# Idle products on TensorE, an earlier GT stage, and the DeltaNet inverses cut differently around the chunks

## The chip, the cores and the metric

The kernel runs on one core of one Trainium2 chip. The metric is the device time of one execution in microseconds. Engines: TensorE (PE), VectorE (DVE), ScalarE (ACT), GpSimd (POOL) and SyncE (SP, which issues most DMAs).

## What is computed

Two layers of a hybrid backbone over 512 latent and 256 context tokens, width 1024. Layer 0 mixes by a gated DeltaNet in both directions (8 heads of 64) and by grouped attention, layer 1 by neighbourhood attention; each layer ends in 16 expert-choice experts. All is float32. The change lies mostly in layer 0's DeltaNet:

```python
def delta_rule_chunked(q, k, v, log_a, beta, s0):
    gam = jnp.exp(jnp.where(tri, g[..., :, None] - g[..., None, :], -jnp.inf))
    kb = kc * bc[..., None]
    m = jnp.where(strict, jnp.einsum('nbhid,nbhjd->nbhij', kb, kc) * gam, 0.0)
    t_mat = m + jnp.eye(L, dtype=m.dtype)
    sol = lax.linalg.triangular_solve(t_mat, rhs, left_side=True, lower=True, unit_diagonal=True)
    u, w = sol[..., :dv], sol[..., dv:]
    a_qk = jnp.einsum('nbhid,nbhjd->nbhij', qc, kc) * gam
    def step(s, inp):
        v_new = u_i - jnp.einsum('bhld,bhdv->bhlv', w_i, s)
        o_i = (jnp.einsum('bhld,bhdv->bhlv', q_i * jnp.exp(g_i)[..., None], s)
               + jnp.einsum('bhij,bhjv->bhiv', a_i, v_new))
        s = (s * jnp.exp(g_last)[..., None]
             + jnp.einsum('bhld,bhlv->bhdv', k_i * jnp.exp(g_last - g_i)[..., None], v_new))
        return s, o_i
```

## The kernel before

The program is written engine by engine. Each engine runs its own list in order and waits on counting semaphores; nothing reorders the lists.

**Chunks and groups.** The 6 tiles of 128 tokens give 12 chunks, (tile, direction), in the order `ORDER` (L1011). They fall into three rounds, `RUNS = [(0, 4), (4, 6), (6, 12)]`, each after one group of two tiles (`GROUPS`, L889), that is, four chunks s = 0 to 3, prepared for it. The lists are in `dn_pe` (L1314), `dn_act` (L1402), `dn_dve` (L1552), `dn_pool` (L1642) and `dn_sync` (L1706).

**Prep of a group** (`prep_pe`, L1172): TensorE turns both tiles (L1184), ScalarE copies the results (`turned_act`), TensorE forms the grams of each tile (t=0, then t=1, L1192). VectorE multiplies the grams with decays in place: four times RM (L1428), then four times EB (L1433), counted by `dn_rm` (`muls`, L1155). ScalarE packs the diagonal 32x32 blocks (`pack_act`, L1325). EB is written out to `attn_rows` by SyncE (L1718) and read back later for the chunk (L1735). `EBS[3]` and `GT` share one place (L1020, L1021), as do `EBS[0]` and `T64S[1]`.

**The inverse** (`Inverse`, L1435): on VectorE, one transpose (L1443), 31 steps of two dependent instructions (L1449, L1451), two transposes at the end (L1456, L1457; each counts `dn_v`). The inverse of group g+1 runs around the chunks of round g: `inverse.steps(24 if g == 0 else 27)` ahead of the chunks, then one step at each of the two hooks of a chunk (`between`, L1543 and L1547), the rest in `end`.

**Levels** (`levels_pe`, L1198; `levels_act`, L1359): the 32x32 inverses are joined to 128x128 ones in four stages, GT (L1212), V32 (L1228, L1230), G64 (L1243) and VAB (L1257, L1260). Between the stages ScalarE moves the results out of PSUM; for group 2 VectorE takes a part (`levels_dve`). ScalarE copies the diagonal blocks into T64 (L1367, L1369) before it waits for the write-out of `EBS[3]` and does the GT copies (L1375, L1376). VectorE zeroes two parts of T64 (`levels_zero_dve`).

**A chunk** (`chunks_pe`, L1280; `chunks_dve`, L1537): TensorE: KS and QS (L1274, L1277), X (L1294), then KS and QS of the next chunk, SM (L1304) and AV (L1310). VectorE: R (L1496, L1498, L1501), a hook, VN and the decay of S (L1510 or L1512, L1515), R of the next chunk, a hook, the sum of S (L1523) and the output (L1526 to L1535). After chunk 11 TensorE goes on with the output products (L1845).

**Elsewhere.** `norm_pe` (L411) turns the normalised rows of layer 1; `turn_tokens(0)` (L2379) turns the first gathered token rows of the experts.

Of the kernel before, what the change touches and what calls it, by code (L numbers as in the profile page):

```python
# [12 lines left out]
P = 128  # L13
# [129 lines left out]
def build(nc, t, out):  # L143

    ctx = ExitStack()
    with ctx:
# [260 lines left out]

        def norm_pe(pe, n, tiles, xn, ctx_too):
            runs, tiles0, ctx0 = before(n)
            pe.wait_ge(xn_ok, tiles0 + len(tiles))  # L410
            for k in range(KT):  # L411
                if k >= 2:
                    pe.wait_ge(am_ok, KT * runs + k - 1)
                    if ctx_too:
                        pe.wait_ge(ac_ok, ctx0 + k - 1)
                for tt in tiles:
                    bank, col = (2 * (k % 2) + 1, tt * P) if tt < CT else (2 * (k % 2), (tt - CT) * P)
                    tr = pe.transpose(ps[:, bank, col:col + P], xn[:, tt, cols(k)], IDENT)
                tr.then_inc(tr_ok, 1)
# [595 lines left out]
        def heads(first, n=P):  # L1015
# [4 lines left out]
        GT = region(19288, 1024, "p (t n) -> p t n", t=2)  # L1020
# [3 lines left out]
        T64S = [H[:, 0:2, 0:512].rearrange("p t (h n) -> p t h n", h=8)] + [  # L1024
            region(first, 1024, "p (t h n) -> p t h n", t=2, h=8) for first in (4096, 8192)]
# [15 lines left out]
        def RM(g):  # L1041
            return RMS[g % 2]
# [61 lines left out]
        def g64(g, s):  # L1104

            if g < 2 or s < 2:
                at = H[:, (2 if g < 2 else 3) + s, 0:512]
            else:
                at = region(4096 + 512 * (s - 2), 512)
            return at.rearrange("p (h n) -> p h n", h=8)  # L1110
# [44 lines left out]
        def muls(g, s):  # L1155

            return 8 * g + 4 + s + 1
# [14 lines left out]
        def prep_pe(pe, g):  # L1172
            pe.wait_ge(dn_qk, 2 * (g + 1))
# [24 lines left out]
        def levels_pe(pe, g, beside=None):  # L1198
            rm, t64 = RM(g), T64S[g]
            pe.wait_ge(dn_v, 3 * g + 2)  # L1200
            if g < 2:
                pe.wait_ge(dn_rm, muls(g + 1, 1))
            else:
                pe.wait_ge(dn_ok, RUNS[1][1])
            for t_ in range(2):
# [8 lines left out]
                mm.then_inc(dn_lp, 1)  # L1214
            for t_ in range(2):
# [64 lines left out]
        def chunks_pe(pe, lo, hi):  # L1280
# [7 lines left out]
            for i in range(lo, hi):  # L1288
# [25 lines left out]
        def dn_pe(pe):  # L1314
# [3 lines left out]
            chunks_pe(pe, *RUNS[0])  # L1318
            prep_pe(pe, 2)
# [5 lines left out]
        def pack_act(act, g):  # L1325
            for s in range(4):
                act.wait_ge(dn_rm, muls(g, s) - 4)
# [31 lines left out]
        def levels_act(act, g):  # L1359
            t64 = T64S[g]  # L1360
            act.wait_ge(dn_v, 3 * g + 2)
            if g == 1:
                act.wait_ge(tile_out[0], spilled(0, 3))
# [6 lines left out]
            if g < 2:  # L1370
                act.wait_ge(tile_out[3], spilled(3, g + 2))
            for t_ in range(2):
                act.wait_ge(dn_lp, lp(GT_, g, t_))
                if g < 2:
                    nc.scalar.activation(GT[96:128, t_, :], ps[96:128, LBANK[t_][1], :], ACT.Copy, scale=-1.0)  # L1375
                nc.scalar.activation(GT[32:64, t_, :], ps[32:64, LBANK[t_][0], :], ACT.Copy, scale=-1.0).then_inc(dn_la, 1)  # L1376
            act.wait_ge(dn_zero, g // 2 + 1)
            for t_ in range(2):
# [7 lines left out]
                nc.scalar.copy(w[32:64, 1, t_, :, 0:32], pair_psum(slice(32, 64), LBANK[t_][0], 1)).then_inc(dn_la, 1)  # L1386
            for t_ in range(2):
# [32 lines left out]
        def prep_dve(dve, g, step):  # L1420
            for s in range(4):
                n = 4 * g + s
                if s % 2 == 0:
                    dve.wait_ge(dn_t, 4 * g + s // 2 + 3)
                if s == 0:
                    dve.wait_ge(rm_in[g % 2], 64 * (g // 2 + 1) + (IN_B if g == 1 else 0))
                r = RM(g)[:, s].rearrange("p (b e) n -> p b e n", e=2)
                nc.vector.tensor_tensor(r, gram_view(s // 2, 0), r, ALU.mult).then_inc(dn_rm, 1)  # L1428
            for s in range(4):
                n = 4 * g + s  # L1430
                dve.wait_ge(row_land[n % 4], 16 * (g + 1))
                e = EB(n).rearrange("p (b e) n -> p b e n", e=2)
                nc.vector.tensor_tensor(e, gram_view(s // 2, 1), e, ALU.mult).then_inc(dn_rm, 1)  # L1433
# [118 lines left out]
        def dn_dve(dve, step):  # L1552
# [3 lines left out]
            for g in range(2):  # L1556
# [3 lines left out]
                inverse.steps(24 if g == 0 else 27)  # L1560
                chunks_dve(dve, g, step, inverse, 1)
# [775 lines left out]
        def moe_pe(pe, l, u0):  # L2337
# [41 lines left out]
            def turn_tokens(p):  # L2379
                if l == 1 and p > 0:  # L2380
# [6 lines left out]
                    return  # L2387
                pe.wait_ge(mp["got"], 16 * (NPAIR * l + p + 1))
# [753 lines left out]
```

## Time and profile before

| | |
|---|---|
| median of 3 runs | 2321.91 us (2320.74 to 2329.42) |
| profiled execution | 2332.07 us |
| its span | 2330.3 us, mean granted TensorE clock 0.939 |
| TensorE busy | 2120.3 us (91%) |
| VectorE busy | 761.3 us (33%) |
| ScalarE busy | 436.6 us (19%) |
| DeltaNet stage | about 455 to 720 us of the span |
| experts | about 845 to 1390 and 1850 to 2310 us |

Times of rows are microseconds from the start of the span. The granted clock is a share of 2.4 GHz: 1.00 is 2.4 and 0.50 is 1.2 GHz. TensorE's busy time counts overlapping products once; its ends are modelled.

### The profile page before, as it was taken

The numbers are of one execution on the slowest core, as the hardware profiler recorded it, in microseconds if no ns is written. First come the engines' busy times: TensorE is split into PE (matmuls) and PEld (weight loads), VectorE is DVE, ScalarE is ACT, GpSimd is POOL, SyncE is SP. The second block draws the span as 40 slices with busy tenths as digits, with TensorE's granted clock in tenths as the row PEclk, the third lists the DMA queues.
The fourth block names the chain that finished last, engine by engine and source line by source line (L and its number), as shares of the span: only waits on it lengthen the run. The fifth ranks groups of instructions, "written<-read, shape, count | busy, mean of one in ns | idle before, by whom it ended". The sixth has DMA issues, their size and how long they took to land.

```text
span 2330.3 us, 32849 instructions
## 1 busy us (share of the span) xinstructions
PE 2120.3 (91%) x13898; PEld 1081.6 (46%) x13898; DVE 761.3 (33%) x1424; ACT 436.6 (19%) x961; POOL 163.1 (7%) x139
## 2 busy tenths in 40 slices
PE   5998999838789969999999988999999599999997
PEld 3544666528785423333333334554674244444442
DVE  2143535588775331101101123000772411111213
ACT  2213446532321110000000012000561000000001
POOL 0000005310110001001111000000000000000000
PEclk9999999967679979999999999999999799999999
DMA  7219765442126169999999982110314499999996
GB/s 292 71 42 355 257 199 201 162 155 100 67 76 222 64 261 364 397 404 399 397 391 398 405 332 76 55 45 0 114 42 185 172 402 420 420 421 420 420 421 273
DMA packets 120156, 576.50 MB, mean 247 GB/s; under 512 B 13984, under 2 KB 26784, under 8 KB 72528
## 3 DMA queue, kind: packets, MB, share of 16 engines
q1 hardware_dynamic: 111904, 546.94, 59.6%
q0 software_dynamic: 7168, 23.83, 3.5%
q10 hardware_dynamic: 944, 3.67, 0.4%
q8 instruction: 112, 1.84, 0.3%
q14 instruction: 28, 0.23, 0.0%
HBM read 537.85 MB, written 34.96 MB: 246 GB/s over the span
## 4 chain that ended last, share of the span: by engine, by line
PE 78%; DMA 10%; DVE 8%; issue 2%; ACT 2%; SPq 0%; DVEq 0%; POOLq 0%; ACTq 0%
PE ps L2354 23%; PE ps L2366 5%; PE ps L510 5%; DMA work_sb<-expert_w_up 4%; PE ps L1845 4%; PE ps L938 4%; PE ps L2723 3%; PE ps L1886 2%; PE ps L2695 2%; PE ps L2704 2%; PE ps L2384 2%; PE ps L2404 2%; DMA ring_sb<-expert_w_up 2%; DMA ring_sb<-ada_w 2%; PE ps L937 2%
## 5 line engine op out<-in xcount | busy, mean ns | idle before, releaser
L2354 PE MATMUL ps<-work_sb 128*32 128x512 f32 (+1 forms) x2416 | 424.5, 597 | 7.9 <-DMA work_sb<-expert_w_up 5.4
L2354 PE MATMUL ps<-ring_sb,work_sb 128*32 128x512 f32 (+1 forms) x1984 | 285.5, 599 | 11.1 <-DMA ring_sb<-expert_w_up 4.5
L2354 PEld LDWEIGHTS ps<-work_sb 128*32 128x32 f32 (+1 forms) x2416 | 128.2, 120 | 219.3 <-issue 216.2
L2354 PEld LDWEIGHTS ps<-ring_sb,work_sb 128*32 128x32 f32 (+1 forms) x1984 | 81.8, 117 | 188.6 <-issue 179.3
L2545 DVE TENSOR_TENSOR work_sb<-ps,work_sb 128x512 f32<-128x512 f32 x32 | 20.6, 685 | 434.1 <-PE ps L2366 329.3
L2476 ACT ACTIVATE work_sb<-ps 128x1024 f32<-128x1024 f32 x16 | 16.4, 1024 | 513.0 <-PE ps L2366 294.2
L510 PE MATMUL ps<-ring_sb,work_sb 128*128 128x512 f32 (+1 forms) x288 | 109.3, 542 | 0.9 <-DVE work_sb L405 0.9
L2366 PE MATMUL ps<-ring_sb,work_sb 128*32 128x512 f32 x768 | 101.0, 597 | 0.0
L2366 PE MATMUL ps<-work_sb 128*32 128x512 f32 x768 | 100.6, 592 | 0.0
L938 PE MATMUL ps<-work_sb,ring_sb 128*128 128x512 f32 x192 | 98.0, 592 | 0.0
L2564 DVE SCALAR_TENSOR_TENSOR work_sb<-ps,work_sb,gates_sb 128x1024 f32<-128x1024 f32 x16 | 20.5, 1283 | 232.8 <-PE ps L2366 124.8
L2486 ACT COPY work_sb<-ps 128x512 f32<-128x512 f32 x32 | 17.3, 589 | 404.2 <-PE ps L2442 404.2
L1845 PE MATMUL ps<-ring_sb,work_sb 128*128 128x512 f32 x192 | 87.3, 608 | 0.0
L246 PE MATMUL ps<-ring_sb,sT_sb 128*32 128x512 f32 x384 | 55.4, 675 | 30.9 <-DMA ring_sb<-ada_w 29.1
L510 PEld LDWEIGHTS ps<-ring_sb,work_sb 128*128 128x128 f32 x288 | 55.6, 194 | 52.5 <-issue 46.4
L2505 DVE TENSOR_TENSOR h_sb<-ps,h_sb 128x512 f32<-128x512 f32 x64 | 42.4, 687 | 100.0 <-PE ps L2404 100.0
L2723 PE MATMUL ps<-ring_sb,work_sb 128*128 128x512 f32 x160 | 68.8, 592 | 0.0
L2495 DVE TENSOR_SCALAR work_sb<-ps,scaleT_sb,modT_sb 128x128 f32<-128x128 f32 x128 | 42.2, 402 | 77.6 <-PE ps L2384 65.0
L2704 PE MATMUL ps<-work_sb,ring_sb 128*128 128x512 f32 x128 | 65.3, 592 | 0.0
L796 DVE TENSOR_REDUCE work_sb<-ps 128x1 f32<-128x768 f32 (+1 forms) x48 | 35.2, 774 | 78.2 <-PE ps L720 78.2
L2404 PE MATMUL ps<-work_sb 128*128 128x512 f32 x128 | 58.9, 604 | 1.5 <-DVE work_sb L2564 1.5
L1886 PE MATMUL ps<-ring_sb,work_sb 128*128 128x512 f32 x128 | 56.7, 595 | 1.7 <-DVE work_sb L2843 1.7
(430 smaller groups left out, 3007.2 us busy)
## 6 DMA issues: line engine op xcount, KB each, us to landing
work_sb<-expert_w_down SPq DMA_DIRECT2D x70, 1024.0 KB, 14.7
work_sb<-expert_w_gate SPq DMA_DIRECT2D x68, 1024.0 KB, 10.9
work_sb<-expert_w_up SPq DMA_DIRECT2D x68, 1024.0 KB, 14.8
ring_sb<-expert_w_gate SPq DMA_DIRECT2D x52, 1024.0 KB, 8.9
ring_sb<-expert_w_up SPq DMA_DIRECT2D x50, 1024.0 KB, 11.9
ring_sb<-expert_w_down SPq DMA_DIRECT2D x50, 1024.0 KB, 15.2
ring_sb<-ada_w SPq DMA_DIRECT2D x96, 512.0 KB, 5.8
ring_sb<-wout SPq DMA_DIRECT2D x16, 512.0 KB, 6.1
```

What stands on the lines that cost most here:

```text
L246: mm = pe.matmul(ps[32 * q:32 * q + 32, bank, :], sT[:, k, :], w[:, a * 512:(a + 1) * 512], start=(k == 0), stop=(k == KT - 1))
L510: mm = pe.matmul(ps[:, j % 4, 0:N], A[:, k, tok_cols(tt):tok_cols(tt) + P], w[:, (k % 2) * N:(k % 2 + 1) * N], start=(k == 0), stop=(k == ...
L937: pe.matmul(ps[:, b + 1, 0:CTX], w[:, k, :], A[:, k, 0:CTX], start=(k == 0), stop=(k == KT - 1))
L938: mm = pe.matmul(ps[:, b, :], w[:, k, :], A[:, k, LO:LO + LAT], start=(k == 0), stop=(k == KT - 1))
L1845: mm = pe.matmul(ps[:, EVEN_BANKS[j % 4], :], YT[:, tt, k, :], w[:, half * 512:half * 512 + 512], start=(k == 0), stop=(k == KT - 1))
L1886: mm = pe.matmul(ps[:, 4 + j % 4, :], c(k), w[:, half * 512:half * 512 + 512], start=(k == 0), stop=(k == KT - 1))
L2354: mm = pe.matmul(ps[g:g + wide, bank + n, :], lat_src[:, k, g:g + wide], us[e][:, n * 512:(n + 1) * 512], start=(k == 0), stop=(k == KT - 1))
L2366: mm = pe.matmul(ps[g:g + 32, bank_c, :], ctx_src(k, e), us[e][:, n * 512:(n + 1) * 512], start=(k == 0), stop=(k == KT - 1))
L2384: mm = pe.matmul(ps[:, k // 4, k % 4 * P:(k % 4 + 1) * P], XM[:, CT + j, cols(k)], TAKE[:, p % 2, j, :], start=(j == 0), stop=(j == LT - 1))
L2404: pe.matmul(ps[:, 4 + g % 4, :], ONEHOT[:, j * P:(j + 1) * P], YL[l][:, half * 512:half * 512 + 512], start=True, stop=True).then_inc(h_mm, 1)
L2704: mm = pe.matmul(ps[:, b, :], w[:, k, :], AO[:, k, LO:LO + LAT], start=(k == 0), stop=(k == KT - 1))
L2723: mm = pe.matmul(ps[:, 2 * (i % 2) + side, :], AO[:, k, v_cols(m):v_cols(m) + P], w, start=(k == 0), stop=(k == KT - 1))
```

## The change

It does five things.

1. **Idle products**: `spin_pe` issues products of the identity with itself, 128x512, into a bank that is free, with no wait and no reader: 7 ahead of layer 1's turning, 16 ahead of prep 0, 8 and 3 between the grams of the two tiles in prep 1 and 2 (in prep 1 after `dn_v` has reached 1), 6 ahead of and 2 behind GT of group 2, 2 behind X of the last chunk of each round, 2 ahead of prep 2, 6 ahead of the first expert's tokens.
2. **Order of the decays**: RM and EB of tile t=0, then RM and EB of t=1. The waits on `dn_rm` follow.
3. **GT and T64 elsewhere**: GT of groups 0 and 1 and T64 of group 1 move to other places, so the waits for the write-outs ahead of them go or move behind. ScalarE does the GT copies first and the T64 copies after them. SyncE no longer waits for V32 ahead of one load.
4. **Steps**: 15 and 24 instead of 24 and 27 ahead of the chunks, two per hook instead of one.
5. For group 2, TensorE waits for chunk 5's output ahead of its 6 idle products, and then for the inverse.

```diff
+        def spin_pe(pe, bank, count):
+            for _ in range(count):
+                pe.matmul(ps[:, bank, :].rearrange("p (r n) -> p r n", r=4), IDENT,
+                          bc(IDENT.unsqueeze(1), [P, 4, P]), start=True, stop=True)
...
+            if n == "n1_1":
+                spin_pe(pe, 4, 7)
             pe.wait_ge(xn_ok, tiles0 + len(tiles))
...
-        GT = region(19288, 1024, "p (t n) -> p t n", t=2)
+        GTS = [H[:, 2:4, 0:512], H[:, 2:4, 0:512], region(19288, 1024, "p (t n) -> p t n", t=2)]
...
-        T64S = [H[:, 0:2, 0:512].rearrange("p t (h n) -> p t h n", h=8)] + [
-            region(first, 1024, "p (t h n) -> p t h n", t=2, h=8) for first in (4096, 8192)]
+        T64S = [H[:, first:first + 2, 0:512].rearrange("p t (h n) -> p t h n", h=8) for first in (0, 4)] + [
+            region(8192, 1024, "p (t h n) -> p t h n", t=2, h=8)]
...
-            if g < 2 or s < 2:
+            if g == 0 or s < 2:
                 at = H[:, (2 if g < 2 else 3) + s, 0:512]
...
-            return 8 * g + 4 + s + 1
+            return 8 * g + 4 * (s // 2) + s % 2 + 3
...
         def prep_pe(pe, g):
+            if g == 0:
+                spin_pe(pe, 0, 16)
             pe.wait_ge(dn_qk, 2 * (g + 1))
...
             for t_, tt in enumerate(GROUPS[g]):
+                if t_ == 1 and g > 0:
+                    if g == 1:
+                        pe.wait_ge(dn_v, 1)
+                    spin_pe(pe, 3, 8 if g == 1 else 3)
                 pe.wait_ge(dn_kt, 2 * g + t_ + 1)
...
         def levels_pe(pe, g, beside=None):
-            rm, t64 = RM(g), T64S[g]
+            rm, t64, GT = RM(g), T64S[g], GTS[g]
+            if g == 2:
+                pe.wait_ge(dn_ok, RUNS[1][1])
+                spin_pe(pe, 0, 6)
             pe.wait_ge(dn_v, 3 * g + 2)
             if g < 2:
                 pe.wait_ge(dn_rm, muls(g + 1, 1))
-            else:
-                pe.wait_ge(dn_ok, RUNS[1][1])
...
+            if g == 2:
+                spin_pe(pe, 0, 2)
...
                 if i + 1 < hi:
                     chunk_first_pe(pe, i + 1)
+                else:
+                    spin_pe(pe, 0, 2)
                 pe.wait_ge(dn_cd, cd("vn", i))
...
             chunks_pe(pe, *RUNS[0])
+            spin_pe(pe, 0, 2)
             prep_pe(pe, 2)
...
-                act.wait_ge(dn_rm, muls(g, s) - 4)
+                act.wait_ge(dn_rm, muls(g, s) - 2)
...
         def levels_act(act, g):
-            t64 = T64S[g]
-            act.wait_ge(dn_v, 3 * g + 2)
-            if g == 1:
-                act.wait_ge(tile_out[0], spilled(0, 3))
+            t64, GT = T64S[g], GTS[g]
+            if g == 2:
+                act.wait_ge(tile_out[3], spilled(3, 3))
+            for t_ in range(2):
+                act.wait_ge(dn_lp, lp(GT_, g, t_))
+                if g < 2:
+                    nc.scalar.activation(GT[96:128, t_, :], ps[96:128, LBANK[t_][1], :], ACT.Copy, scale=-1.0)
+                nc.scalar.activation(GT[32:64, t_, :], ps[32:64, LBANK[t_][0], :], ACT.Copy, scale=-1.0).then_inc(dn_la, 1)
+            act.wait_ge(dn_v, 3 * g + (3 if g == 1 else 2))
...
-            if g < 2:
-                act.wait_ge(tile_out[3], spilled(3, g + 2))
-            for t_ in range(2):
-                act.wait_ge(dn_lp, lp(GT_, g, t_))
...
+            if g == 1:
+                act.wait_ge(tile_out[0], spilled(0, 3))
             for t_ in range(2):
                 for d in range(2 if g < 2 else 1):
                     act.wait_ge(dn_lp, lp(G64_, g, t_, d))
...
-                inverse.steps(24 if g == 0 else 27)
-                chunks_dve(dve, g, step, inverse, 1)
+                inverse.steps(15 if g == 0 else 24)
+                chunks_dve(dve, g, step, inverse, 2)
...
-                if n == 11:
-                    sp.wait_ge(dn_lp, lp(V32_, 0, 1))
                 sp.dma_start(EB(n), mask_rows[n].rearrange("p (h n) -> p h n", h=8)).then_inc(row_land[n % 4], 16)
...
+                if l == 0 and p == 0:
+                    spin_pe(pe, TOKEN_BANK[0], 6)
                 pe.wait_ge(mp["got"], 16 * (NPAIR * l + p + 1))
```

The decays of a tile are now issued as

```python
                for s in (2 * t_, 2 * t_ + 1):
                    r = RM(g)[:, s].rearrange("p (b e) n -> p b e n", e=2)
                    nc.vector.tensor_tensor(r, gram_view(t_, 0), r, ALU.mult).then_inc(dn_rm, 1)
                for s in (2 * t_, 2 * t_ + 1):
                    n = 4 * g + s
                    dve.wait_ge(row_land[n % 4], 16 * (g + 1))
                    e = EB(n).rearrange("p (b e) n -> p b e n", e=2)
                    nc.vector.tensor_tensor(e, gram_view(t_, 1), e, ALU.mult).then_inc(dn_rm, 1)
```

## Rows read from the trace of the kernel before

**Rows 1.** Stretches: span, busy (instructions) PE, PEld, DVE, ACT, POOL; clock; DMA.

```profile
492.00:546.00 54.00, 22.88 (x463) 22.45 (x464) 47.12 (x101) 19.91 (x44) 7.81 (x12) 0.50 0.35 128
546.50:570.00 23.50, 21.34 (x185) 20.84 (x184) 21.05 (x39) 0.00 (x0) 2.11 (x2) 1.00 0.18 59
...
710.50:720.00 9.50, 9.24 (x29) 6.97 (x30) 5.80 (x11) 0.60 (x2) 1.34 (x2) 0.50 0.43 151
```

**Rows 2.** Chain that ended last, 430 to 870 us: start, us, what.

```profile
519.28 5.04 DMA attn_rows<-work_sb
529.71 6.77 PE ps L1243 x61
...
603.58 2.12 issue
...
733.88 6.87 PE ps L1845 x16
```

**Rows 3.** VectorE's timeline: start, us, engine, line, operation, count, [idle before <-releaser].

```profile
472.14 4.62 DVE L1428 TENSOR_TENSOR work_sb<-ps,work_sb 128x1024 f32<-128x1024 f32 x4 [4.58 <-PE ps L1192]
...
506.56 1.97 DVE L1456 STREAM_TRANSPOSE work_sb<-work_sb 128x1024 f32<-128x1024 f32 x1
...
510.11 4.62 DVE L1428 TENSOR_TENSOR ring_sb<-ps,ring_sb 128x1024 f32<-128x1024 f32 x4
...
522.39 0.20 DVE L1449 TENSOR_TENSOR work_sb<-work_sb 128x31 f32<-128x31 f32 x1
...
533.63 0.42 DVE L1449 TENSOR_TENSOR work_sb<-work_sb 128x256 f32<-128x256 f32 x1
...
545.04 0.69 DVE L1496 TENSOR_TENSOR work_sb<-ps,work_sb 128x512 f32<-128x512 f32 x1 [3.60 <-PE ps L1274]
...
548.62 0.69 DVE L1510 TENSOR_TENSOR work_sb<-ps,work_sb 128x512 f32<-128x512 f32 x1 [1.53 <-PE ps L1294]
...
573.50 0.85 DVE L1523 TENSOR_TENSOR work_sb<-work_sb,ps 64x256 f32<-64x256 f32 x2 [1.64 <-PE ps L1304]
...
576.81 0.69 DVE L1534 TENSOR_TENSOR work_sb<-ps,work_sb 128x512 f32<-128x512 f32 x1 [1.73 <-PE ps L1310]
...
584.95 4.62 DVE L1428 TENSOR_TENSOR work_sb<-ps,work_sb 128x1024 f32<-128x1024 f32 x4 [2.93 <-PE ps L1192]
...
621.58 0.69 DVE L1496 TENSOR_TENSOR work_sb<-ps,work_sb 128x512 f32<-128x512 f32 x1 [3.17 <-PE ps L1274]
```

**Rows 4.** TensorE's timeline.

```profile
459.62 2.79 PE L926 MATMUL ps<-base_sb,work_sb 128*128 128x128 f32 x12 [4.68 <-ACT work_sb L969]
465.39 3.65 PE L1184 MATMUL ps<-base_sb,work_sb 128*128 128x128 f32 x16 [2.98 <-DVE work_sb L1000]
...
573.19 3.51 PE L1310 MATMUL ps<-work_sb,h_sb 128*128 128x64 f32 x16
...
710.76 2.08 PE L1304 MATMUL ps<-work_sb 128*128 128x128 f32 x8 [3.13 <-DVE work_sb L1512]
```

**Rows 5.** ScalarE's timeline.

```profile
511.37 6.61 ACT L1330 COPY h_sb<-ring_sb 32x256 f32<-32x256 f32 x16 [26.96 <-DVE ring_sb L1428]
...
524.35 0.59 ACT L1375 ACTIVATE work_sb<-ps 32x512 f32<-32x512 f32 x1 [3.84 <-DMA attn_rows<-work_sb]
...
527.63 0.36 ACT L1381 COPY ring_sb<-ps 32x256 f32<-32x256 f32 x1 [0.88 <-PE ps L1230]
```

**Rows 6.** Stretch of G64 and VAB in round 0, columns as in rows 1.

```profile
529.70:542.80 13.10, 12.45 (x128) 12.26 (x128) 10.85 (x27) 6.65 (x14) 0.00 (x0) 0.50 0.48 176
```

**Rows 7.** Timelines of VectorE and TensorE at the first tokens and at layer 1's norm.

```profile
837.24 0.17 DVE L2266 TENSOR_SCALAR work_sb<-ps 64x16 uint32<-64x16 f32 x1
...
841.37 1.96 PE L2390 MATMUL ps<-base_sb,work_sb 128*128 128x128 f32 x8 [6.11 <-DMA work_sb<-xm_rows,work_sb]
...
1405.71 5.12 PE L418 MATMUL ps<-base_sb,work_sb 128*128 128x128 f32 x24 [4.88 <-DVE work_sb L393]
```

**Rows 8.** Stretch at the start of layer 0's experts, columns as in rows 1.

```profile
840.00:850.00 10.00, 8.32 (x44) 3.89 (x48) 2.64 (x8) 3.76 (x9) 1.86 (x2) 0.50 0.34 110
```

More of the change, by code:

```diff
@@ L1369, in levels_act @@
                 nc.scalar.copy(t64[r, :, :, 32 * b:32 * b + 32], diag(VUP, 1)[r])
-            if g < 2:
-                act.wait_ge(tile_out[3], spilled(3, g + 2))
-            for t_ in range(2):
-                act.wait_ge(dn_lp, lp(GT_, g, t_))
-                if g < 2:
-                    nc.scalar.activation(GT[96:128, t_, :], ps[96:128, LBANK[t_][1], :], ACT.Copy, scale=-1.0)
-                nc.scalar.activation(GT[32:64, t_, :], ps[32:64, LBANK[t_][0], :], ACT.Copy, scale=-1.0).then_inc(dn_la, 1)
             act.wait_ge(dn_zero, g // 2 + 1)
@@ L1420, in prep_dve @@
         def prep_dve(dve, g, step):
[L1421 to L1425, printed above, removed]
-                    dve.wait_ge(rm_in[g % 2], 64 * (g // 2 + 1) + (IN_B if g == 1 else 0))
[L1427 to L1433, printed above, removed]
+            for t_ in range(2):
+                dve.wait_ge(dn_t, 4 * g + t_ + 3)
+                if t_ == 0:
+                    dve.wait_ge(rm_in[g % 2], 64 * (g // 2 + 1) + (IN_B if g == 1 else 0))
+                for s in (2 * t_, 2 * t_ + 1):
+                    r = RM(g)[:, s].rearrange("p (b e) n -> p b e n", e=2)
+                    nc.vector.tensor_tensor(r, gram_view(t_, 0), r, ALU.mult).then_inc(dn_rm, 1)
+                for s in (2 * t_, 2 * t_ + 1):
+                    n = 4 * g + s
+                    dve.wait_ge(row_land[n % 4], 16 * (g + 1))
+                    e = EB(n).rearrange("p (b e) n -> p b e n", e=2)
+                    nc.vector.tensor_tensor(e, gram_view(t_, 1), e, ALU.mult).then_inc(dn_rm, 1)
         class Inverse:
@@ L1459, in levels_zero_dve @@
         def levels_zero_dve(dve, g):
-            if g == 1:
-                dve.wait_ge(tile_out[0], spilled(0, 3))
             nc.vector.memset(T64S[g][0:32, :, :, 32:64], 0.0)
@@ L1465, in levels_dve @@
         def levels_dve(dve, stage):
-            g, t64 = 2, T64S[2]
+            g, t64, GT = 2, T64S[2], GTS[2]
+            if stage == GT_:
+                dve.wait_ge(tile_out[3], spilled(3, 3))
             w = WX[:, w_slots(g):w_slots(g) + 4].rearrange("p (t d) h n -> p d t h n", d=2)
```

## The prediction

> **What bounds the kernel now.** The stretch table comes first: the change touches only the DeltaNet stage (455 to 720 us of the span) and three places where TensorE resumes after a pause. Look at the clock column beside TensorE's busy time: between 492 and 546 us TensorE works 22.9 of 54 us at a granted clock of 0.50 (1.2 GHz), VectorE 47.1; from 546.5 to 570 the clock is 1.00 (2.4 GHz) and VectorE works 21.1 of 23.5 us; from 710.5 to 720 it is 0.50 again with TensorE busy 9.2 of 9.5 us [rows 1]. Second, the chain of waits: before each round of levels it runs through the DMA that writes attention rows away (5.0 us), because GT lies where EBS[3] lay; then 6.8 us of G64 products; in the second round also 2.1 us in which TensorE's queue simply stood [rows 2]. Third, VectorE's timeline: its idle time is 4.6 us ahead of the first decays, 3.6 us at the first chunk, 1.5 us in it, 1.6 and 1.7 us in chunk 3, and 3.2 us ahead of chunk 4 [rows 3]. So levels are bound by the chain DMA, ScalarE, TensorE; chunks 0 to 3 are bound by VectorE.
>
> **Idle products in front of prep 0.** One 128x512 product takes 6.87/16 = 0.43 us at full clock [rows 2], so 0.86 at half. TensorE is free at 459.62 + 2.79 = 462.4 and the first transpose now starts at 465.39 [rows 4]; 16 products do not fit into 3.0 us. The clock came back 3.4 to 3.7 us after products of full width began at 542.8 [rows 1, 6], and 8.6 us after 841.4 [rows 7, 8]. Counted from 459.6, it returns at 463.0 to 468.2, so 0.6 to 5.8 us of the products are slow and they end at 462.4 + 6.9 + half of that, 469.6 to 472.2. I take 470.3. Then 8 transposes (0.9, half of 3.65/2 [rows 4]), two ScalarE copies (1.1) and 16 grams at full clock (1.8) make 3.9 us: VectorE starts its decays at 474.2, not 472.14 [rows 3], **+2.1** (+1.4 to +4.0). This is on the path: VectorE then works without a gap to the end of the inverse.
>
> **Idle products inside prep 1.** They wait for the first transpose of the inverse (506.56 + 1.97 = 508.5 [rows 3], now 510.6). 8 of them, at first at half clock: 4.3 to 6.9 us, I take 6.0, then 16 grams, 1.8. Gram t=1 is ready 7.8 us after dn_v 1. VectorE needs it after four multiplications of 4.62/4 = 1.15 us that begin at 510.11, 1.65 us after dn_v 1 [rows 3]: at 6.25 us. So **VectorE waits 1.6 us** (0 to 3).
>
> **Reordered decays, GT and T64 moved (round 0).** The wait for the DMA goes; what is late next is ScalarE. RM s=3 is ready at 510.11 + 2.1 + 4.6 + 1.6 + 2.3 = 520.7. Then, all on ScalarE: the last 4 of the packing copies (6.61/16 each, 1.7), 4 GT copies (2.4), the 4 t64 copies that used to hide in the DMA wait (2.5), 6 V32 copies (2.1) [rows 5]. Sum 529.4 to 529.8, against G64's 529.71 today [rows 2]. **Gain 0**: without the two delays it would be 3.6.
>
> **15 and 24 steps (round 0).** VectorE, 3.7 us late (2.1 + 1.6), starts its steps at 526.1 instead of 522.39; 15 steps take 533.63 - 522.39 = 11.2 us [rows 3] and end at 537.3. The first chunk's R still comes at 545, since G64 to KS keeps its length: level products left the clock at 0.50 although TensorE was busy 12.45 of 13.1 us [rows 6]. VectorE idles 7.7 us, and steps 16 to 24 (545.04 - 3.60 - 533.63 = 7.8 us [rows 3]) move into chunks that VectorE bounds. Of these, 1.1 us fit into the 1.53 us wait in chunk 0 and 0.9 into the 1.64 us in chunk 3. Net **+5.8** at the end of chunk 3.
>
> **Idle products in chunk 3 and ahead of prep 2.** TensorE waits for vn there and the clock fell: AV took 3.51 us, and SM, as in chunk 11, 2.08 [rows 4]; at full clock half. Two products (0.9 us) lie in that wait (3.13 us in chunk 11, longer now in chunk 3) and cost nothing. If the clock stays up, SM and AV no longer hold VectorE: -2.3 (its 1.73 us wait for AV and part of that for SM), and prep 2's transposes and grams take 3.9 instead of 6.6 us: -2.7. Sum of round 0 where it stays up: 5.8 - 2.3 - 2.7 = **+0.8**; where it doesn't, +5.8 to +7. I hold the first a little likelier, since the pause is cut by half.
>
> **Round 1.** Same reorder with slack: 3 idle products lie in 4.6 us of decays. Gram t=0 was there at 584.95, R came at 621.58 [rows 3], G64 15.3 us before it as in round 0: 21.4 us. Now four decays and RM s=2, 3 (6.9), packing (2.2), GT (2.4), then the zeroed T64, ready 12.3 us after the gram, t64 (2.5) and V32 (2.0): 16.8 us. **-4.6**, of which 2.1 is the queue's stall [rows 2], now beside ScalarE's copies. VectorE's 24 steps end within 1 us of the first R, so the 3.17 us of idle time [rows 3] is used; 7 steps in 4 hooks instead of 4 in 4 add 2.1 us, all into waits for TensorE. Running sum -3.8 (or +1.4).
>
> **Round 2.** GT copies go ahead of t64 on ScalarE: G64 1.2 to 2 us earlier, **-1.5**. Six products after chunk 5 end before VectorE's two transposes (3.8 us) do.
>
> **Tail.** Two products between X and SM of chunk 11. Today SM starts at half clock after 3.1 us idle [rows 4]. If the clock holds, SM and AV take 2.6 us less and the first 4 us of the output products 1.9 less: -4.5; if not, 0. I take **-1.5**, a third.
>
> **Layer 1's norm and the experts.** 7 products of 0.43 fit into 4.88 us of idle time; the first 6 transposes (1.3 of the 5.12 us) and what they hold up gain 0.6 to 1.2 [rows 7]: **-1.2**. Six products ahead of the first tokens start at 837.24 + 0.17 = 837.4, cold, and end at 841.7 to 842.7, where the rows land at 841.37 [rows 7]: up to 1.3 late, against up to 2.6 won from a stretch of 10 us at clock 0.50 [rows 8]. -2 to +1, I take **-1**. No later stage loses it: TensorE stays busy with the experts.
>
> **Sum** -3.8 - 1.5 - 1.5 - 1.2 - 1 = -9 with the clock up in chunk 3, -3.8 without; between them I take -6. The profiled execution took 2332.07 us (span 2330.3), 10.2 above the median of 2321.91: it would become 2326, the median **2316 us**.
>
> By the Trainium skill (TensorE: Matmul & The Clock Gate, What's actually happening) the chip "sets K/N based on how busy the PE has been recently". Taken at its word, round 0's levels should have regained full clock, and rows 6 say they didn't; by it the sum would be that of the first rival.
>
> **Rivals.** (1) The idle products carry the full clock into the level products. From 529.8 to R, 15.3 us would become 7.7, so R comes at 537.5, just where the 15 steps end: -7.6; round 1 stays with VectorE's steps; round 2 gains 6. With the -9 above: about -22, 2300 us. For: the matching times; against: rows 6, and pauses of 3 us and more remain ahead of V32. Chance 0.15. (2) The clock isn't held anywhere (idle products too few after the pauses): -3.8 without the 3.7 of tail, norm and experts: 0, 2322 us. Chance 0.22. (3) Slower: TensorE's queue is in order, so at half clock the 16 products cost 13.8 us and prep 0 begins at 476.2, 10.8 late; prep 1's cost 2.5 more, and longer chunks (9.5 instead of 7 us) let the clock fall in chunks 1 to 3, 1 to 2 us each. With round 1 and later gains: +8 to +15, 2334 us. It decides from about 5 us of further delay in prep 0. Against: full-width products did bring the clock back each time. Chance 0.08. (4) The change is right as told: 0.55.
>
> **How the numbers follow.** 0.5% of 2322 is 11.6 us, about what this kernel's measurements tell from none. Faster by more: rival 1 (0.15) and the case where every clock term comes in (-9, -3 more in the tail, -1 more in the experts: 0.12). Slower by more: half of rival 3 and 0.03 for what the sum has missed. Range 2301 to 2330: below lies the far half of rival 1, above rival 3.
>
> **What would show it.** In the changed profile: VectorE's first decay near +2 (clock 1.00 in prep 0); a wait of 1 to 3 us ahead of RM s=2 of group 1, its releaser the grams; ScalarE without a DMA wait ahead of GT; G64 of round 0 where it was; VectorE idle some 7 us ahead of the first R; no idle time in chunks 0 to 2 and each chunk 2 us longer; clock 1.00 from 571 to prep 2 and after chunk 11. It is wrong if the level products run at clock 1.00 (rival 1), if the 16 products take over 9 us (rival 3), or if VectorE still waits in chunks 1 and 2, for then the moved steps cost less than 5.8 us.

## The result

The changed kernel is slower. On one chip its median is 2334.43 us (20 runs, 2325.48 to 2342.79) against 2325.18 of the kernel before (20 runs); the ratio is 1.0035, 95% interval 1.0024 to 1.0047, so +8.1 us (+5.6 to +10.9; the ratio is that of the means, the medians lie 9.3 us apart). Timed again on another chip: 2335.63 against 2326.91, 1.0035 (1.0021 to 1.0049). The forecast was 2316, 6 us below the 2321.91 that three runs of the kernel before had given; 3.3 us of the distance to 2334.43 are that base, which twenty runs put at 2325.18. Medians of the kernel before differ by up to 3.3 us between the chips used here, so each ratio below is to the kernel before on the same chip. The profiled execution took 2335.36 us, span 2333.6, clock 0.959.

TensorE's timeline after (start, us, engine, line, operation, count, [idle before <-releaser]). L410 is the idle products, L933 the conv's transposes, L1193 and L1205 the transposes and grams of prep 0 and 1, L1226 GT:

```profile
457.00 2.61 PE L933 MATMUL ps<-base_sb,work_sb 128*128 128x128 f32 x12 [4.68 <-ACT work_sb L976]
459.40 14.68 PE L410 MATMUL ps<-base_sb 128*128 128x512 f32 x32
473.93 1.91 PE L1193 MATMUL ps<-base_sb,work_sb 128*128 128x128 f32 x16
476.22 3.73 PE L1205 MATMUL ps<-work_sb 64*128 64x256 f32 x32 [0.38 <-ACT work_sb L1369]
...
514.84 9.19 PE L410 MATMUL ps<-base_sb 128*128 128x512 f32 x16 [22.35 <-DVE work_sb L1474]
523.95 2.00 PE L1205 MATMUL ps<-work_sb 64*128 64x256 f32 x16
525.88 2.21 PE L1226 MATMUL ps<-work_sb 32*32 32x32 f32 x128
```

They answer to [rows 4]. Read the counts: `spin_pe(pe, 0, 16)` left 32 instructions, the 8 in prep 1 left 16. All idle products of 455 to 720 us are 43 calls (16, 8, 3, 6, 2, three times 2, 2), and their group has 86 instructions; the output products are 96 calls in both kernels (12 halves of 8 blocks) and 192 instructions. Groups of the kernel after, the first of that stretch, the second of the page (busy us, mean ns of one | idle before):

```profile
L410 PE MATMUL ps<-base_sb 128*128 128x512 f32 x86 | 41.9, 635 | 23.2 <-DVE work_sb L1474 22.4 <-DVE h_sb L1550 0.9
```

```profile
L1861 PE MATMUL ps<-ring_sb,work_sb 128*128 128x512 f32 x192 | 85.0, 595 | 0.0
```

So **a float32 product of 512 columns is two instructions**, and a transpose is one. The 16 instructions of [rows 2]'s last row are 8 calls: a product costs 6.87 / 8 = 0.86 us at full clock, not 0.43. The idle products of prep 0 took 14.3 us up to the first transpose at 473.93, although the granted clock was 0.95. VectorE (L1446 is RM, L1514 R, L1528 VN, L1541 the sum of S, L1552 the output):

```profile
478.25 2.35 DVE L1446 TENSOR_TENSOR work_sb<-ps,work_sb 128x1024 f32<-128x1024 f32 x2 [13.31 <-PE ps L1205]
...
526.00 2.35 DVE L1446 TENSOR_TENSOR ring_sb<-ps,ring_sb 128x1024 f32<-128x1024 f32 x2 [4.99 <-PE ps L1205]
...
552.92 0.69 DVE L1514 TENSOR_TENSOR work_sb<-ps,work_sb 128x512 f32<-128x512 f32 x1 [7.88 <-PE ps L1290]
558.17 0.69 DVE L1528 TENSOR_TENSOR work_sb<-ps,work_sb 128x512 f32<-128x512 f32 x1 [2.12 <-PE ps L1310]
...
589.16 0.85 DVE L1541 TENSOR_TENSOR work_sb<-work_sb,ps 64x256 f32<-64x256 f32 x2 [0.55 <-PE ps L1322]
...
591.73 0.69 DVE L1552 TENSOR_TENSOR work_sb<-ps,work_sb 128x512 f32<-128x512 f32 x1 [0.99 <-PE ps L1328]
...
597.64 2.36 DVE L1446 TENSOR_TENSOR work_sb<-ps,work_sb 128x1024 f32<-128x1024 f32 x2 [0.64 <-PE ps L1205]
```

4.58 us of idle time ahead of the first decay in [rows 3] are now 13.31, and a wait of 4.99 for the second tile's grams is new. Both stand in the chain that ended last (start, us, what):

```profile
459.61 14.47 PE ps L410 x32
...
476.22 2.01 PE ps L1205 x16
...
514.84 9.19 PE ps L410 x16
...
537.59 6.77 PE ps L1259 x61
```

Work that computes nothing stands in this chain for 23.7 us; not all of it is lost, since TensorE had pauses there before. The last line is G64, as long as in [rows 2], 7.9 us later in the span and 10.5 later counted from the conv's last transposes.

The table follows the loss. Times are us from the start of the conv's last transposes (L926 [rows 4], L933 after), since everything ahead of them moves by some us from one execution to the next. Points: first decay; R of chunk 0; DO of chunk 3 (the product that leads to its output); first decay of group 2; R of chunk 4; R of chunk 6; first output product; first expert product. Two profiles of one kernel are given as such.

| | decay | R 0 | DO 3 | decay g2 | R 4 | R 6 | out | experts |
|---|---|---|---|---|---|---|---|---|
| before | 12.5 | 85.4 | 114.8 | 125.3 | 162.0 | 209.6 | 256.3 | 385.2 |
| before again (f1) | 11.3 | 84.2 | 113.5 | 123.8 | 160.7 | 208.2 | 254.9 | 383.5 |
| changed | 21.3 | 95.9 | 133.0 | 140.6 | 173.8 | 217.7 | 260.5 | 389.1 |
| changed again (c2) | 21.2 | 95.8 | 132.9 | 140.5 | 173.6 | 217.8 | 260.6 | 390.8 |
| b3: before + 16 | 21.1 | 94.0 | 123.5 | 134.3 | 171.8 | 216.0 | 260.9 | 389.5 |
| a1: no idle products | 12.1 | 81.7 | 115.9 | 125.6 | 158.5 | 205.3 | 252.1 | 381.1 |
| b1: that, old steps | 12.1 | 83.1 | 113.5 | 124.3 | 159.3 | 205.7 | 250.4 | 378.4 |
| a2: changed, old steps | 21.0 | 97.0 | 127.2 | 134.0 | 169.2 | 216.0 | 258.8 | 388.0 |
| a4: changed, no tokens' 6, no norm's 7 | 20.9 | 95.2 | 131.9 | 138.6 | 171.6 | 219.0 | 261.8 | 389.1 |
| a3: 3 and 2 | 10.5 | 80.6 | 115.5 | 125.2 | 158.3 | 203.0 | 245.7 | 375.3 |
| c1: 3 and 8 | 10.1 | 85.2 | 119.5 | 127.0 | 160.1 | 203.9 | 246.7 | 375.4 |
| d1: a3, no tokens' 6 | 10.1 | 80.0 | 114.9 | 124.6 | 157.7 | 204.7 | 249.1 | 376.0 |
| d2: d1, 24 and 24 steps | 10.3 | 81.7 | 112.2 | 119.0 | 152.1 | 198.6 | 243.0 | 369.7 |
| d3: a3, old steps | 10.1 | 81.4 | 111.9 | 118.7 | 153.9 | 200.3 | 243.1 | 371.8 |

Against the mean of the two before, the changed kernel is 9.3 us late at the first decay, 11.1 at R 0, 18.9 at DO 3, and then gains: 16.0, 12.4, 8.9, 5.0 at the first output product, 5.6 at the experts. How far a single trace bears: a3 and d1 run the same instructions up to 810 us and differ by 3.4 at `out`. And from the first expert product to the first product that adds the experts' results back, the fourteen profiles give 541 to 550 us without a pattern by kernel: the first profile after shows 548.0 against 543.8 before, its repetition 543.2. The 2.5 us between 5.6 here and the 8.1 of all runs are within the latter's interval.

### The profile page after: what moved, and what is told of

It is laid out like the page before. It is cut to its first block, busy times and chain, and to the rows that moved or that the text cites. A ratio compares the mean times of both kernels' runs of the same rounds, so it can differ in the third digit from the quotient of the medians.

```text
span 2333.6 us, 33069 instructions
## 1 busy us (share of the span) xinstructions
PE 2145.4 (92%) x14010; PEld 1083.7 (46%) x14010; DVE 764.1 (33%) x1424; ACT 436.6 (19%) x961; POOL 163.3 (7%) x139
## 4 chain that ended last, share of the span: by engine, by line
PE 78%; DMA 9%; DVE 8%; ACT 2%; issue 2%; SPq 0%; DVEq 0%; POOLq 0%; ACTq 0%
PE ps L2370 23%; PE ps L2382 5%; PE ps L517 5%; DMA work_sb<-expert_w_up 5%; PE ps L1861 4%; PE ps L945 4%; PE ps L2741 3%; PE ps L1902 2%; PE ps L2713 2%; PE ps L2722 2%; PE ps L2400 2%; PE ps L2422 2%; PE ps L410 2%; DMA ring_sb<-ada_w 2%; PE ps L944 2%
## 5 line engine op out<-in xcount | busy, mean ns | idle before, releaser
L1861 PE MATMUL ps<-ring_sb,work_sb 128*128 128x512 f32 x192 | 85.0, 595 | 0.0
L410 PE MATMUL ps<-base_sb 128*128 128x512 f32 x112 | 54.9, 640 | 25.5 <-DVE work_sb L1474 22.4
L2741 PE MATMUL ps<-ring_sb,work_sb 128*128 128x512 f32 x160 | 68.8, 592 | 0.0
## 6 DMA issues: line engine op xcount, KB each, us to landing
work_sb<-expert_w_up SPq DMA_DIRECT2D x68, 1024.0 KB, 15.2
ring_sb<-expert_w_up SPq DMA_DIRECT2D x50, 1024.0 KB, 12.6
```

The source lines that it names most:

```text
L410: pe.matmul(ps[:, bank, :].rearrange("p (r n) -> p r n", r=4), IDENT, bc(IDENT.unsqueeze(1), [P, 4, P]), start=True, stop=True)
L1861: mm = pe.matmul(ps[:, EVEN_BANKS[j % 4], :], YT[:, tt, k, :], w[:, half * 512:half * 512 + 512], start=(k == 0), stop=(k == KT - 1))
L2741: mm = pe.matmul(ps[:, 2 * (i % 2) + side, :], AO[:, k, v_cols(m):v_cols(m) + P], w, start=(k == 0), stop=(k == KT - 1))
```

## The experiments

**Theory T**: the idle products cost twice what the forecast said and stand in TensorE's queue ahead of prep 0 and prep 1's second grams. **R1**: the loss is the new cut of the steps. **R2**: it is the idle products at the tokens and what the experts' loads make of it.

**a1**, no idle products (they are no part of what is computed):

```diff
-            if g == 0:
-                spin_pe(pe, 0, 16)
...
-                    spin_pe(pe, 3, 8 if g == 1 else 3)
```

and all others likewise.

> The changed kernel without any idle products (they are no part of what is computed), all else as changed. Theory T (a float32 product is two matmul instructions in the rows, so an idle product costs 0.86 us at full and 1.72 us at half clock; 16 of them hold prep 0 up by 8.7 us and 8 hold prep 1 up by 5): from the last conv transposes to VectorE's first decay 15.2 us as in the kernel before (21.3 to 24 with the 16), no 5.0 us of idle time between the fourth and the fifth decay of group 1; what the idle products give back later (chunk 3, round 2, tail, tokens) is lost. Sum: 4 to 10 us below the changed kernel, so within 4 us of the kernel before. Rival R1 (the loss comes from 15 and 24 steps with two per hook): stays 5 to 9 us above the kernel before. Rival R2 (the loss comes from the idle products of the tokens and of layer 1's norm, and from what they do to the experts' loads): falls by 3 to 5 us, all of it behind 830 us of the span.

Measured: ratio 0.999 (0.9975 to 1.0006), 10 us below the changed kernel's. The 15.2 us of the expectation were counted from another row; by the table's count it is 12.1 against 21.3, and no wait between the decays is left. All together the idle products lose. R1 and R2 fall as main causes: the new steps are still in, and the gain is there ahead of the tokens (8.4 us at `out`).

**a2**, the steps of before:

```diff
-                inverse.steps(15 if g == 0 else 24)
-                chunks_dve(dve, g, step, inverse, 2)
+                inverse.steps(24 if g == 0 else 27)
+                chunks_dve(dve, g, step, inverse, 1)
```

> The changed kernel with 24 and 27 steps of the inverses ahead of the chunks and one per hook, as before. T: round 0's first R stays where it is in the changed kernel, since VectorE idles 7.9 us ahead of it there and nine more steps take 7.8; the chunks of round 0 get back up to 5.8 us, of which round 1, bound by the inverse of group 2, keeps part: 2 to 6 us below the changed kernel, still 2 to 6 above the kernel before. R1: all of the loss goes, 8 us or more below the changed kernel, at or under the kernel before. R2: no change, within 2 us of the changed kernel.

Measured: 1.0014 (0.9997 to 1.0031), about 5 us below. VectorE has no idle time ahead of R of chunk 0 now, DO 3 comes 5.8 us earlier, `out` 1.7: as T had it. The steps carry part of the loss, the smaller one (the intervals of the two ratios overlap; the two traces carry it).

**a3**, fewer idle products:

```diff
-                spin_pe(pe, 0, 16)
+                spin_pe(pe, 0, 3)
...
-                    spin_pe(pe, 3, 8 if g == 1 else 3)
+                    spin_pe(pe, 3, 2 if g == 1 else 3)
```

> The changed kernel with 3 idle products instead of 16 ahead of prep 0 and 2 instead of 8 inside prep 1. T: 3 products take 5.2 us at half clock where 3.0 us of idle time stood, so VectorE's first decay is 1 to 3 us later than in the kernel before instead of 8.7; in prep 1 the wait between the decays falls from 5.0 to 0 to 1.5 us; 7 to 11 us below the changed kernel, so 0 to 3 us below the kernel before. R1: within 3 us of the changed kernel. R2: the same, within 3 us of the changed kernel.

Measured: 0.9963 (0.9946 to 0.9979), 2319.89 us: 8.6 below the kernel before, some 17 below the changed one. T expected 0 to 3 below the kernel before. Part of the difference shows at prep 0. TensorE's and VectorE's timelines of a3:

```profile
460.68 3.78 PE L410 MATMUL ps<-base_sb 128*128 128x512 f32 x6
464.29 1.91 PE L1193 MATMUL ps<-base_sb,work_sb 128*128 128x128 f32 x16
466.58 3.72 PE L1205 MATMUL ps<-work_sb 64*128 64x256 f32 x32 [0.38 <-ACT work_sb L1369]
```

```profile
468.62 2.36 DVE L1446 TENSOR_TENSOR work_sb<-ps,work_sb 128x1024 f32<-128x1024 f32 x2 [2.59 <-PE ps L1205]
...
511.73 2.36 DVE L1446 TENSOR_TENSOR ring_sb<-ps,ring_sb 128x1024 f32<-128x1024 f32 x2 [0.41 <-PE ps L1205]
```

Six instructions took 3.78 us, not 5.2, since the clock returned within them (0.50 from 456.0 to 462.5 us, 1.00 from 463.0), and the 16 transposes took 1.91 instead of 3.65 [rows 4]. VectorE's idle time fell from 4.58 to 2.59. Three idle products are worth some 2 us here (first decay at 10.1 to 10.5 in the five profiles that have them, 11.3 to 12.5 in the four without any), sixteen cost 9. The rest of the gain lies further on: beside a1, which has no idle product, a3 is 1.1 us earlier at R 0 and 6.4 at `out`, 4.1 of it between R 6 and `out`, where two idle products stand in the tail.

**a4**, without the 6 at the tokens and the 7 at layer 1's norm.

> The changed kernel without the 6 idle products ahead of the first tokens and the 7 ahead of layer 1's norm. T: token rows land at 841 and are turned 2.2 us earlier than in the changed kernel, at half clock again; first expert product within 1 us, layer 1's norm takes 0.6 to 1.2 us more. Sum within 2 us of the changed kernel. R2: the expert stage loses the 5 us that it gained over the kernel before, 4 to 6 us below the changed kernel. R1: within 2 us, as T.

Measured: 1.0011 (0.9994 to 1.0029), about 5.6 us below the changed kernel. T said within 2; R2's 4 to 6 came as a number, though the two intervals overlap, and R2's place for it, the experts, doesn't hold: they took 544.6 us, against 548.0 and 543.2 in the two profiles of the changed kernel. The trace doesn't carry 5.6 us either. TensorE after, at the first tokens:

```profile
836.83 6.89 PE L410 MATMUL ps<-base_sb 128*128 128x512 f32 x12 [2.25 <-issue]
843.55 1.11 PE L2408 MATMUL ps<-base_sb,work_sb 128*128 128x128 f32 x8
...
846.12 1.92 PE L2370 MATMUL ps<-ring_sb,work_sb 128*32 128x512 f32 x16 [0.36 <-DVE work_sb L2513]
```

Among the profiles with the tail's idle products, the tokens are turned 126.0 to 127.6 us after `out` where the 6 are in (6 profiles) and 123.3 to 123.9 where they are out (3). That is 3.1 us, of which the turning and what follows give 0.8 back (2.6 instead of 3.4 us to the first expert product): a loss of 2.3. At layer 1's norm it is a draw. After and before (L2436 and L2418 add the experts' results back, L425 and L418 turn the normalised rows):

```profile
1394.15 10.54 PE L2436 MATMUL ps<-work_sb 128*128 128x512 f32 x24 [2.24 <-DVE work_sb L2588]
1404.52 6.17 PE L410 MATMUL ps<-base_sb 128*128 128x512 f32 x14
1410.53 1.59 PE L425 MATMUL ps<-base_sb,work_sb 128*128 128x128 f32 x12
```

```profile
1388.60 12.23 PE L2418 MATMUL ps<-work_sb 128*128 128x512 f32 x24 [2.24 <-DVE work_sb L2570]
```

The 7 products took 6.17 us in a pause of 4.88 [rows 7]. The first transpose starts 5.8 us after the last adding product, in place of 4.9. The 24th ends 10.1 us after that product in all eight profiles with the 7, and 9.8 to 10.1 us after it in the six without: what the 7 hold up, the faster transposes give back.

**b1**, a1 with the steps of before: only the order of the decays and the places of GT and T64 are left.

> The changed kernel without any idle products and with the steps of before (24 and 27, one per hook): only the order of the decays and the new places of GT and T64 are left. T: the wait for the write-out of attention rows is gone and nothing holds prep up, so R of round 0 comes 2 to 4 us earlier than before (85.4 us after the last conv transposes) and the output products 4 to 6 earlier than before (256.3). Time 3 to 6 us below the kernel before, at or up to 3 us below the run with the new steps. Rival (what the forecast said: ScalarE takes the place of the DMA wait in round 0, so nothing is gained there, and 4.6 us in round 1): R of round 0 where it was, within 1 us.

Measured: 0.9986 (0.9971 to 1.0). `out` is 4.5 to 5.9 us earlier than in the two profiles of before, as T had it, R 0 1.1 to 2.3, where T had 2 to 4. ScalarE shows that the wait for the write-out [rows 5] is gone and ScalarE's own work stands in its place, from packing to GT without idle time:

```profile
509.60 3.30 ACT L1335 COPY h_sb<-ring_sb 32x256 f32<-32x256 f32 x8 [1.23 <-DVE ring_sb L1432]
512.92 0.59 ACT L1371 ACTIVATE h_sb<-ps 32x512 f32<-32x512 f32 x1
```

**b3**, the kernel before with the 16 ahead of prep 0:

```diff
         def prep_pe(pe, g):
+            if g == 0:
+                spin_pe(pe, 0, 16)
```

> The kernel before with nothing but the 16 idle products ahead of prep 0. T (0.86 us each at full, 1.72 at half clock, all of it in the way): first decay 21 us after the last conv transposes instead of 12.5, and since VectorE then works without a gap, the output products 7 to 9 us later, the kernel 6 to 9 us slower. Rival (0.43 us each, as the forecast had it): first decay 1.4 to 4 us later, the kernel 1 to 4 us slower.

Measured: 1.0034 (1.0021 to 1.0048), +7.9 us, first decay at 21.1:

```profile
458.75 14.56 PE L410 MATMUL ps<-base_sb 128*128 128x512 f32 x32
```

```profile
477.47 4.62 DVE L1435 TENSOR_TENSOR work_sb<-ps,work_sb 128x1024 f32<-128x1024 f32 x4 [13.18 <-PE ps L1199]
```

One call of `spin_pe`, added alone, costs as much as the whole change, whose other gains and losses about cancel. At 0.43 us each it would have been 1 to 4. At `out` only 4.6 to 6.0 of it are in the trace, less than the 7 to 9 expected: the clock stayed up from 672 to 712 us there, where it fell at 693 and 710 before. It fell at 686 in f1 and not at all from 659 to 699 in b1, which have no idle products either, so this is not the work of the 16.

**c1**, 3 ahead of prep 0, 8 left in prep 1.

> The changed kernel with 3 instead of 16 idle products ahead of prep 0, and 8 left inside prep 1. T: the two delays add up. First decay at 10.5 us as in the run with 3 and 2, then 4.6 to 5 us of idle time between the fourth and fifth decay of group 1 again, R of round 0 at 85 us, output products 3 to 5 us later than with 3 and 2 and 10 to 11 us earlier than in the changed kernel: 10 us below it. Rival (the delays overlap, so that the 8 alone cost nothing on the path): within 1.5 us of the run with 3 and 2.

Measured: 0.9973 (0.9956 to 0.9991), 2322.53 us, 13.1 below the changed kernel on the same chip. Hence the 16 alone are the main term. The 8 hold R 0 up by 4.7 us against a3, as expected:

```profile
512.57 2.36 DVE L1446 TENSOR_TENSOR ring_sb<-ps,ring_sb 128x1024 f32<-128x1024 f32 x2 [5.45 <-PE ps L1205]
```

At `out` only 1.0 is left and the medians don't tell it from none, so this expectation failed. Most of it comes back between DO 3 and group 2's first decay, 7.6 us in c1 and 9.7 in a3: the clock was at 0.50 from 571 to 574 us in c1 and from 572 to 578.5 in a3, where AV of chunk 3 held VectorE for 1.64 us and prep 2 for 2.12 (0.96 and 0.66 in c1). It repeats: d1, like a3 with 2, has 9.7 again, and both profiles of the changed kernel, with 8, have 7.6. Why the clock fell later or for longer in the one than in the other stays open.

**c2**, the changed kernel again.

> The changed kernel itself, timed beside the three others. Its profile shows what differs between two executions of one kernel. T: DeltaNet stage within 1 us of the first profile, and the length of layer 0's experts anywhere in the 541 to 548 us that six profiles gave, so that the 5 us lost there in the first profile are no effect of the change. R2: the experts take 547 to 549 us again.

Measured: above; stage within 0.2 us, experts 543.2. R2's 5 us are no effect of the change.

**d1**, a3 without the 6 at the tokens.

> The changed kernel with 3 idle products ahead of prep 0 and 2 inside prep 1, and without the 6 ahead of the first tokens. T: those 6 stand in front of the rows' landing: the first turning of tokens comes 107.7 to 108.4 us after the second group of output products where they are left out, 110.5 to 111.4 where they are there, of which 0.8 comes back in the turning. So 1 to 3 us below the run with 3 and 2: 9 to 12 us below the kernel before. Rival (the forecast's term: the 6 gain 1 us): 0 to 2 us above the run with 3 and 2.

Measured: 0.9961 (0.9947 to 0.9976), 2316.82 us, like a3. The two ratios differ by 0.0002. T had 1 to 3 us below a3; the 2.3 us of the traces are too few for these times to tell.

**d2**, d1 with `inverse.steps(24)` in both rounds and `chunks_dve(dve, g, step, inverse, g + 1)`.

> As the run with 3 and 2 and without the 6 of the tokens, but 24 steps ahead of the chunks in both rounds, one per hook in round 0, two in round 1. T: VectorE's idle time of 7.9 us ahead of R of round 0 takes the nine steps; R of round 0 at 80.6 to 82.5 us after the last conv transposes, end of chunk 3 2 to 4 us earlier than with 15 steps (115.5), of which 1 to 3 us are left at the output products (245.7 with 15). Time 1 to 3 us below the same kernel with 15 steps. Rival (the steps cost nothing, since round 1 waits for TensorE): output products within 0.5 us.

Measured: 0.9943 (0.9925 to 0.9962), 2311.0 us, 13 us below the kernel before (9 to 17), some 4 below d1, where 1 to 3 were expected, and the fastest here, though its interval overlaps those of d1 and d3. DO 3 is 2.7 to 3.3 us earlier than with 15 steps, `out` 2.7 to 6.1. VectorE's last step ends where R begins, with no idle time:

```profile
534.43 0.36 DVE L1469 TENSOR_TENSOR work_sb<-work_sb 128x192 f32<-128x192 f32 x1
534.82 0.69 DVE L1514 TENSOR_TENSOR work_sb<-ps,work_sb 128x512 f32<-128x512 f32 x1
```

**d3**, a3 with the steps of before.

> The changed kernel with 3 and 2 idle products and the steps of before (24 and 27, one per hook). T: as from the changed kernel to the same with the old steps, end of chunk 3 4 to 6 us earlier than with 15 and 24 (115.5 after the last conv transposes) less 1 to 2 us of a later R, output products 1.5 to 2 us earlier (245.7): about 2 us below the run with 3 and 2. R1 (15 and 24 with two per hook is where the loss was): 8 us or more below it.

Measured: 0.9953 (0.9937 to 0.9968): 2 us below a3, not 8 (the intervals overlap). DO 3 3.6 us earlier, `out` 2.6. That is what R1 is worth.

**f1**, the kernel before again.

> The kernel before itself, for a second profile. The medians say that the change costs 8 us, the pairs of profiles only 4 to 6 up to the first product of the experts (385.2 us after the last conv transposes before, 389.1 and 390.8 changed). T: the first profile of before, 10 us above its median, held 2 to 4 us of bad luck in this stretch (TensorE's clock fell at 693 us), so the second one has the first product of the experts 381 to 384 us after the conv transposes and the output products at 252 to 255. Rival (the missing 3 us lie behind 845 us, in the experts or later): 385 us again.

Measured: 383.5 and 254.9. The first profile of before was 1.4 to 1.7 us late there. The expectation's reason for it doesn't hold: f1 has the same short fall of the clock (686 to 689 us), and 1.2 us of the difference are there at the first decay, where the clock was at 1.00 for 3 us among the transposes in f1 (457.5 to 460.5) and at 0.50 from 458 to 471 in the first profile.

## Why the prediction was wrong, by its own steps

**The unit price of an idle product failed**, and with it the first term. "0.43 us" came from 6.87 us over the 16 instructions of one row of [rows 2], without asking how many calls these were; L1845's 192 instructions against 96 calls in the kernel would have told. By the Trainium skill (FP8 and Floating Point Precision, TensorE Precision Notes) a true float32 product makes four passes through the array; 512 columns at 2.4 GHz, four times, are an estimate of 0.85 us. The measured 0.86 agrees. Prep 0 was to be +2.1; it was +8.7 against [rows 3] and +9.3 against the mean of both profiles. The transposes and grams behind it did run at full clock, as forecast. At the first expert product the terms of the forecast make -7.8 with the clock up in chunk 3 (-3.8, -1.5, -1.5 and -1), and +5.6 came; 11.1 of these 13.4 us are there at R 0.

**Prep 1**: a wait of 1.6 us (0 to 3) was forecast, 4.99 measured; same price, same step. It came where it was foreseen, between the fourth and the fifth decay. TensorE had idled 22.35 us ahead of these products, which the wait for `dn_v` holds back to where their length counts.

**Reorder of round 0**: right. The two delays sum to 14.3 us, R 0 is only 11.1 late, so the order gained 3.2; a1 shows 3.1 without them, and the forecast said 3.6.

**Steps**: 7.7 us of idle time ahead of R were forecast, 7.88 measured. +5.8 at the end of chunk 3: a2 against the changed kernel has 5.8, a3 against d3 3.6, a1 against b1 2.4, so 5.8 is the top of what the pairs show. The forecast carried it whole to the end of its sum; in these pairs 1.7 to 2.6 us of it are left at `out`.

**Chunks 0 to 2** were to have no idle time, but in chunk 0 VectorE waited 2.12 us for X and 0.52 for KS. TensorE was still at half clock, for the level products left it there, as forecast; it came back 7.0 us after R 0, against 1.3 and 1.1 in the two profiles of before. Stretches after (span, busy (instructions) PE, PEld, DVE, ACT, POOL; clock; DMA): V32 and most of G64, VAB and KS, chunk 0, tail, tokens:

```profile
530.00:542.00 12.00, 8.04 (x233) 7.91 (x234) 10.88 (x28) 10.52 (x24) 0.00 (x0) 0.50 0.71 265
543.00:552.90 9.90, 9.23 (x90) 9.04 (x90) 1.91 (x5) 3.50 (x6) 2.04 (x2) 0.50 0.64 229
553.00:560.00 7.00, 7.00 (x33) 6.80 (x33) 4.22 (x9) 0.00 (x0) 0.00 (x0) 0.50 0.33 123
...
711.00:720.00 9.00, 7.64 (x40) 5.05 (x40) 7.91 (x15) 0.82 (x2) 1.26 (x2) 1.00 0.71 275
836.80:850.00 13.20, 12.53 (x60) 5.95 (x64) 2.64 (x8) 3.76 (x9) 2.80 (x4) 0.88 0.38 111
```

From R 0 to DO 3 it makes 37.1 us instead of 29.3. The steps took 8.0 us more of VectorE's time in that stretch (12.6 against 4.6), and its waits came to 3.2 us in both kernels (1.53 and 1.64 before [rows 3]; 2.12, 0.52 and 0.55 after). So the 2.0 us of steps that the forecast let fit into waits of chunks 0 and 3 were paid too.

**Clock in chunk 3 and prep 2**: between the two cases. It fell in SM and AV of chunk 3, but was back at 591 us and stayed up through prep 2 (571 to 587 us: 1.00; 587.5 to 590.5: 0.50; 591 to 607: 1.00), where before it was 0.50 from 571 to 583.5. SM and AV took 1.96 and 2.77 us, not the half of 2.08 and 3.51. VectorE's waits of 1.64, 1.73 and 2.93 us [rows 3] fell to 0.55, 0.99 and 0.64, 4.1 together where 5.0 were forecast; DO 3 to group 2 is 2.8 us shorter. **Round 1**: -4.6 forecast, -3.6 measured. **Round 2**: -1.5 forecast, -3.5 measured in the changed kernel, but that stretch (R 4 to R 6) took 44 to 47 us in kernels with the same instructions there and 46.8 in a1, so a single profile can't tell the term. **Tail**: a third of a chance was given to the clock's holding. It held (1.00 in the fourth stretch above, 0.50 in [rows 1]): 2.4 us at SM and AV (2.73 us from SM to `out`, 5.18 before) and 2.2 in the first 32 instructions of the output products (13.95 against 16.20), close to the 4.5 of the case that it would hold. At `out` the clock is at 1.00 in all nine profiles with these two products and at 0.50 in all five without. Its rows, with 4 instructions for 2 products:

```profile
711.49 1.94 PE L410 MATMUL ps<-base_sb 128*128 128x512 f32 x4
714.78 1.16 PE L1322 MATMUL ps<-work_sb 128*128 128x128 f32 x8 [1.36 <-DVE work_sb L1530]
...
717.51 13.95 PE L1861 MATMUL ps<-ring_sb,work_sb 128*128 128x512 f32 x32
```

**Tokens**: -1 forecast, +2.3 in the traces; the unit price again. **Norm**: -1.2 forecast, none within 0.3 measured; the unit price once more, 6.17 us for the 7.

**The rivals.** The third one, slower, gave prep 0 at 13.8 us and 2334 us, and that is what came, the number by luck. Its mechanism was the in-order queue, which is right, but at half clock, which isn't: the clock was 0.95. It got 0.08 because "full-width products did bring the clock back each time", true and beside the point, since at full clock twice the instructions take the same 14 us. The first rival fell with the clock of 0.50 in VAB and KS, the second with the tail and chunk 3. What the forecast drew from the Trainium skill (TensorE: Matmul & The Clock Gate, What's actually happening), full clock in levels that keep TensorE busy, isn't borne out here either: 9.23 of 9.90 us busy at 0.50.

## What to carry to other kernels

Before a repeated operation is priced from a merged row, divide the row's instruction count by the calls in the code. Work put in to keep an engine's clock up has to be about as short as the pause that it fills: 3 products (3.78 us) in a pause of 3 us gained 2 us, 2 (1.94 us) in one of 3.1 us gained 3.3 to 4.7, 7 (6.17 us) in one of 4.9 us gained nothing, and 16 in the pause of 3 us lost 9, since in an in-order queue all that depends on the engine waits behind them. Steps that are moved should fill measured idle time of their engine (24 ahead of round 0 with 7.9 us free) before they go into a stretch that it bounds.

## What the chip showed beyond this

Little idle work was enough to bring the clock back: in a3 it returned within three products, and two in the tail went with a clock that stayed up, nine profiles of nine. GT's 128 products of 32x32 took 2.21 us at full clock straight behind the idle products, and the clock then fell at 529.2 us in the pause behind them; from 543 to 552.9 us TensorE worked 9.2 of 9.9 us, mostly on 64x64 level products, and the clock stayed at 0.50. It rose only 7 us into the chunks. Executions of the same instructions differ by up to 3.4 us in the DeltaNet stage (a3 and d1 at `out`). The clock falls at different places in them (d1 has a fall from 683 to 686 us that a3 hasn't), but that this is all of the difference is not shown. Layer 0's experts spread over 8 us.
